# A hybrid retention and sliding-window block on one core: other orders for odd and even head pairs in attention, and a slab's weights prepared over 11 steps instead of 7

## The chip, the core and the metric

One core of one Trainium2 chip runs the whole program in one launch. The metric is the device time in microseconds of one execution, taken as the median of three runs. All arithmetic is float32; large matrix products are made of three products each, of a rounded high half and the remainder (hi\*hi, lo\*hi, hi\*lo).

## The reference, cut to what matters

1024 tokens and 16 meta tokens of width 1024 go through one block: a normalization, one wide input projection (`w_in`), retention (4 heads), sliding-window attention (16 query heads, 4 key heads, width 64, window 128), two gated branch products, an output product, and a feed-forward part with squared ReLU. The attention, for each block of 128 tokens:

```python
keys = jnp.concatenate([k_meta, kn], axis=1)      # 16 meta keys + 2 blocks of 128
scores = einsum('bqhgd,bkhd->bhgqk', qn, keys) - slopes * dist
scores = jnp.where(valid, scores, -jnp.inf)
m = jnp.maximum(jnp.max(scores, axis=-1, keepdims=True), sink)
p = jnp.exp(scores - m)
probs = p / (jnp.sum(p, axis=-1, keepdims=True) + jnp.exp(sink - m))
out = einsum('bhgqk,bkhd->bqhgd', probs, vals)
```

## The kernel before, in words

Every engine has its own program, written out by hand: the order of the lines is the order in which the engine issues, and semaphores tie the engines together. The change lies in the attention stage, from about 495 to 735 us.

**Steps and pairs.** The 8 token blocks of 128 with 16 heads each make 64 pairs of heads (`NPAIR`; pair T is block T//8, heads 2(T%8) and 2(T%8)+1). The stage has 68 steps T. A pair passes through the engines like this:

- TensorE, step T: the scores of pair T (`scores`, L1529), the last thing of its step.
- VectorE, step T: `top` writes the sinks (L2941) and makes one reduction for each of the two heads, which adds the distances and takes the extreme (L2945, into PR and NM).
- ScalarE, step T: `weigh`, an exponential for each head with its sum (L2170).
- VectorE, step T: `inverse`, the reciprocal of the sums (L2978, RC).
- GpSimd, step T+1: the normalization, PR times RC, one instruction for each head (L1102).
- SP, step T+1: `copy_p`, a DMA from PR to PW (L841).
- TensorE, step T+3 (`LAG`): `transpose_p`, into banks 4 and 6 (L1543, L1546), just ahead of the scores of pair T+3.
- ScalarE, step T+3: `take_p`, the high half PTH (L2147) and, in odd pairs, the part of the meta keys PTM (L2149). VectorE, step T+3: `lo_p`, the low halves (L2953, L2957).

Two pairs make a group G. `values(G)` (L1561, L1565) runs on TensorE in the odd step 2G+5, ahead of that step's transposes. ScalarE evicts its result in the same step (`take_y`, L2155, into YA). SP then copies the upper half of YA to RT by two DMAs (L857), in step 2G+5, behind `copy_p`. GpSimd adds the lower half by two accumulating DMAs (L1118) in step 2G+7, after it has waited on `yc_done` for SP's two copies to have landed.

**Beside that**, in every step TensorE makes two or three gate steps (`gate_step`): eight k-tiles for each of eight outputs of a slab of `w_in`. The weights of a slab are eight tiles; for each, ScalarE makes the high half (`split_hi`, L1768), VectorE the low half (`split_lo`, L2412), and SP loads the raw tile. `new_slabs(T)` tells which tiles of the next slab are split in step T: those that belong to the gate steps i of that step. For slabs 4 and 5 the eight tiles go with gate steps 56 to 63 of the slab before. ScalarE evicts a gate through tanh (L2025); from gate 16 on VectorE multiplies (L2973).

**The next block.** Every 8 steps VectorE and ScalarE prepare the next block's queries and keys: `normed_q` and `normed_kn` in steps with T%8 = 0, `hi_q`/`lo_q` at 2, `hi_kn`/`lo_kn` at 3, `hi_v`/`lo_v` at 5; TensorE transposes them (L1578, L1586) and `take_next_q` (L2115) and `take_next_k` (L2913) evict them.

**Orders within a step, before the change.** VectorE: `take_next_k`, `top`, `lo_p`, preparation of the next block, `gated`, one split, `inverse`, the other splits. ScalarE: tanh, `take_p`, `take_y` (odd steps), preparation, `take_next_q`, up to two splits, `weigh`, the other splits. GpSimd: normalization of pair T-1, reload of the distances DT (T%8 = 1), load of KV (T%8 = 4), and in odd steps the two adds L1118. SP: `copy_p(T-1)`, in odd steps the two copies L857, then loads of weights and stores of gates. All four wait in the order of their programs: a wait holds everything behind it.

Of the kernel before, what the change touches and what calls it, by code (L numbers as in the profile page):

```python
# [10 lines left out]
ALU = mybir.AluOpType  # L11
# [6 lines left out]
T = 1024  # L18
NB = T // P
# [55 lines left out]
NPAIR = 8 * NB  # L75
# [78 lines left out]
ST_SLAB = ((1, 4), (2, 3), (5, 6))  # L154
X1, XT2, XT4, ZS, XT6 = 0, 4, 8, 12, 16
XT_AT = {2: XT2, 4: XT4, 6: XT6}
QUAD = {2: 0, 3: 3, 4: 2, 5: 1}


def new_slabs(T):  # L160

    out = []
    for i in gate_steps(T):
        slab, k = SLAB_D + i // 64, i % 64
        if 56 <= k < 60 or k >= 60 and slab + 1 < SLAB_E:
            out.append((slab + 1, k - 56))
        elif k >= 62:
            out.append((slab + 1, k - 58))
    return out
# [65 lines left out]
def build(nc, x, meta, g_mix, w_in, g_ret, g_q, g_k, sinks, w_ret, w_swa, w_out, g_mlp, w_up, w_down,  # L235
          c_ident, c_mask, c_cols, c_dist, x_ch, g_ch, out):
    with ExitStack() as ctx:
# [180 lines left out]

        def y_place(G, par):

            n, g = G // 4, G % 4
            return RT[par * HD:(par + 1) * HD, g // 2, n, (g % 2) * 256:(g % 2 + 1) * 256]\
                .rearrange("p (r t) -> p r t", r=2)
# [5 lines left out]
        def y_part(G, half, par):  # L429

            return y_tile(G)[half * HD:(half + 1) * HD, :].rearrange("p (r a t) -> p r a t", r=2, a=2)[:, :, par, :]
# [531 lines left out]
        def _(pool):  # L963
# [130 lines left out]
            load_kv(3)  # L1094
            load_sq(NB - 1)
            for T in range(STEPS + 2):
                if 1 <= T <= NPAIR:
                    b = (T - 1) % 3
                    pool.wait_ge(rc_rdy, T)
                    for hl in range(2):  # L1100
                        keys = PR[:, b, pr_keys((T - 1) // 8, hl)]
                        pr = pool.tensor_scalar(keys, keys, RC[:, b, hl:hl + 1], None,  # L1102
                                                ALU.mult)
                    pr.then_inc(pn_rdy, 1)
                if T % 8 == 1 and 2 <= T // 8 + 1 < NB:
                    n = T // 8 + 1
                    pool.wait_ge(nm_rdy, HS * (n - 1))
                    pool.dma_start(DT[:, n % 2, :], c_dist[n]).then_inc(dt_full[n % 2], 16)
                if T % 8 == 4 and 2 <= T // 8 < 6:
                    n = T // 8 - 2  # L1110
                    pool.wait_ge(pv_full, 4 * (n + 2))
                    pool.wait_ge(qf_rdy, n + 2)
                    load_kv(n + NKV)
                if T >= LAG + 4 and T % 2 == 1:
                    G = (T - LAG - 4) // 2
                    pool.wait_ge(yc_done[G % 2], 32 * (G // 2 + 1) + (16 if G % 2 else PL0))
                    for par in range(2):
                        pool.dma_start(y_place(G, par), y_part(G, 1, par), accum_op=ALU.add)\  # L1118
                            .then_inc(yf_done[G % 2], 16)

            pool.wait_ge(gst_done[0], 16 * (8 + NAHEAD // 2))
            pool.wait_ge(gst_done[1], 16 * (8 + NAHEAD // 2))
# [636 lines left out]
        def _(act):  # L1759
# [414 lines left out]
            for T in range(STEPS):  # L2174
                for i in gate_steps(T):
                    if i % 8 == 7:
                        c = i // 8
                        if c >= NAHEAD + 2:
                            act.wait_ge(gat_done[c % 2], 16 * ((c - NAHEAD) // 2))
                        g = tanh_gate(ACT_D + c, c % 8, 8 + min(c, NAHEAD + c % 2) // 2)  # L2180
                        g.then_inc(a_free if c < 16 else th_rdy, 1)
                if LAG <= T < NPAIR + LAG:
                    take_p(T - LAG)
                if T >= LAG + 2 and T % 2 == 1:
                    take_y((T - LAG - 2) // 2)
                if T % 8 == 2 and T // 8 + 1 < NB:
                    hi_q(T // 8 + 1)
                if T % 8 == 3 and T // 8 + 1 < NB:
                    hi_kn(T // 8 + 1)
                if T % 8 == 5 and T // 8 + 1 < NB:  # L2190
                    hi_v(T // 8 + 1).then_inc(qh_rdy, 1)
                if T in NEXT_Q:
                    take_next_q(*NEXT_Q[T])
                if T > NPAIR + 1:
                    for slab, k in new_slabs(T):
                        split_hi(slab, k)
                if NPAIR + 1 <= T < NPAIR + 3:
                    act.wait_ge(sc_full, HS * NB)
                    for b in range(4):
                        hi_ys(b, T - NPAIR - 1)  # L2200
                splits = new_slabs(T) if T <= NPAIR + 1 else []
                for slab, k in splits[:2]:
                    split_hi(slab, k)
                if T < NPAIR:
                    weigh(T)
                for slab, k in splits[2:]:
                    split_hi(slab, k)


# [195 lines left out]
        def _(dve):  # L2405
# [570 lines left out]
            def inverse(T):  # L2976
                dve.wait_ge(e_rdy, T + 1)
                dve.reciprocal(RC[:, T % 3, :], RS[:, T % 3, :]).then_inc(rc_rdy, 1)  # L2978

            for T in range(STEPS):  # L2980
                if T in NEXT_K:
                    take_next_k(*NEXT_K[T])
                if T < NPAIR:
                    top(T)
                if LAG <= T < NPAIR + LAG:
                    lo_p(T - LAG)
                if T == NPAIR + 2:
                    gated(T - 1)
                    for slab, k in new_slabs(T - 1):
                        split_lo(slab, k)  # L2990
                if T > NPAIR + 1:
                    for slab, k in new_slabs(T):
                        split_lo(slab, k)
                if NPAIR + 1 <= T < NPAIR + 3:
                    for b in range(4):
                        lo_ys(4 * (T - NPAIR - 1) + b, b, T - NPAIR - 1)
                splits = new_slabs(T) if T <= NPAIR else []
                if T % 8 == 0 and T // 8 + 1 < NB:
                    normed_q(T // 8 + 1)
                    for slab, k in splits[:1]:  # L3000
                        split_lo(slab, k)
                    inverse(T)
                    normed_kn(T // 8 + 1)
                    splits = splits[1:]
                if T % 8 == 2 and T // 8 + 1 < NB:
                    lo_q(T // 8 + 1)
                if T % 8 == 3 and T // 8 + 1 < NB:
                    lo_kn(T // 8 + 1)
                if T % 8 == 5 and T // 8 + 1 < NB:
                    lo_v(T // 8 + 1).then_inc(ql_rdy, 1)  # L3010
                if T != NPAIR + 1:
                    gated(T)
                for slab, k in splits[:1]:
                    split_lo(slab, k)
                if T < NPAIR and not (T % 8 == 0 and T // 8 + 1 < NB):
                    inverse(T)
                for slab, k in splits[1:]:
                    split_lo(slab, k)
# [380 lines left out]
```

## Time and profile before

| | |
|---|---|
| runs | 1621.65 us median of 3 (1620.79 to 1626.78) |
| the profiled execution | 1623.07 us, of which the span from the first to the last instruction is 1621.3 |
| TensorE busy | 1603.1 us, 99% of the span |
| VectorE, ScalarE, GpSimd busy | 66%, 48%, 25% of the span |

In the profile PE is TensorE's products, PEld its weight loads, DVE is VectorE, ACT ScalarE, POOL GpSimd, SP SyncE. Busy time of GpSimd includes the time in which it issues its DMAs. `out<-in` are the names of tiles, `L` a line of the kernel. Idle time of an engine is put down to what ended it; "issue" means that the profile names nothing. The granted clock (PEclk) is 1.00 at TensorE's upper level.

### The profile page before, as it was taken

How to read it: one execution, taken by the hardware profiler on the slowest of the kernel's cores; microseconds unless marked ns; L12 is line 12 of the kernel's file. 1: busy time of each engine (PE TensorE's matmuls, PEld its weight loads, DVE VectorE, ACT ScalarE, POOL GpSimd, SP SyncE). 2: the span in 40 equal slices, each digit the busy share in tenths (PEclk: the TensorE clock that was granted, in tenths of full speed). 3: DMA queues.
4: the chain of work that ended last, by engine and by line, in shares of the span. 5: the costliest groups of instructions: out<-in, count | busy, mean ns of one | idle time of the engine just before them, and what ended most of it. 6: DMA issues, size and time to landing. Idle time of an engine off the chain costs nothing.

```text
span 1621.3 us, 22775 instructions
## 1 busy us (share of the span) xinstructions
PE 1603.1 (99%) x7942; PEld 1335.2 (82%) x7942; DVE 1062.5 (66%) x2063; ACT 781.8 (48%) x1615; POOL 406.4 (25%) x584
## 2 busy tenths in 40 slices
PE   9999999999999999999999999999999999999999
PEld 7888888888888787878888888888888888888887
DVE  7984556666566778766564438876666656766675
ACT  6733244455456778772222126655555544444442
POOL 0111011121135888874221000121111222100000
PEclk9999999999999999999999999999999999999999
DMA  8533323265344575667553223354444389733452
GB/s 296 180 102 117 111 104 104 97 215 207 136 154 135 160 182 149 178 163 244 168 197 113 72 66 117 121 178 156 150 143 145 121 306 365 244 98 98 148 183 92
DMA packets 132113, 255.95 MB, mean 158 GB/s; under 512 B 15024, under 2 KB 52320, under 8 KB 132000
## 3 DMA queue, kind: packets, MB, share of 16 engines
q1 hardware_dynamic: 88304, 135.89, 26.4%
q0 software_dynamic: 43408, 118.48, 22.3%
q8 instruction: 64, 1.05, 0.3%
q14 instruction: 49, 0.40, 0.1%
q10 hardware_dynamic: 288, 0.14, 0.0%
HBM read 159.67 MB, written 69.47 MB: 141 GB/s over the span
## 4 chain that ended last, share of the span: by engine, by line
PE 93%; POOL 2%; DVE 2%; DMA 1%; ACT 1%; issue 1%; DVEq 0%; ACTq 0%
PE bank L1226 29%; PE bank L1231 29%; PE bank L1230 29%; POOL PR L1102 2%; PE bank L1529 1%; PE bank L1561 1%; PE bank L1543 1%; DMA PW<-PR 1%; POOL RT L1118 1%; PE bank L1269 0%; PE bank L1661 0%; PE bank L1445 0%; PE bank L1611 0%; DVE WL L2412 0%; PE bank L1578 0%
## 5 line engine op out<-in xcount | busy, mean ns | idle before, releaser
L1226 PE MATMUL bank<-WH,ADH 128*128 128x512 f32 x448 | 174.3, 389 | 0.0
L1230 PE MATMUL bank<-WH,ADL 128*128 128x512 f32 x448 | 174.3, 389 | 0.0
L1231 PE MATMUL bank<-WL,ADH 128*128 128x512 f32 x448 | 174.3, 389 | 0.0
L1102 POOL TENSOR_SCALAR PR<-PR,RC 128x272 f32<-128x272 f32 (+1 forms) x128 | 142.9, 1349 | 36.7 <-DVE RC L2978 36.7
L2338 ACT CAST ADH<-ARAW 128x512 fp32r<-128x512 f32 x112 | 69.6, 621 | 170.9 <-PE bank L1231 156.8
L3234 DVE TENSOR_TENSOR ADL<-ARAW,ADH 128x512 fp32r<-128x512 f32 x112 | 77.5, 692 | 97.0 <-ACT ADH L2338 97.0
L1226 PE MATMUL bank<-HN,WH 128*128 128x512 f32 x344 | 138.0, 401 | 0.0
L1231 PE MATMUL bank<-HN,WH 128*128 128x512 f32 x344 | 135.9, 395 | 0.0
L1230 PE MATMUL bank<-HN,WL 128*128 128x512 f32 x344 | 135.7, 394 | 0.0
L1226 PE MATMUL bank<-SOPH,WH 128*128 128x512 f32 x256 | 99.8, 390 | 0.0
L1231 PE MATMUL bank<-SOPL,WH 128*128 128x512 f32 x256 | 99.6, 389 | 0.0
L1230 PE MATMUL bank<-SOPH,WL 128*128 128x512 f32 x256 | 99.6, 389 | 0.0
L1231 PEld LDWEIGHTS bank<-WL,ADH 128*128 128x128 f32 x448 | 84.1, 188 | 17.6
L1226 PEld LDWEIGHTS bank<-WH,ADH 128*128 128x128 f32 x448 | 84.1, 188 | 17.4
L1230 PEld LDWEIGHTS bank<-WH,ADL 128*128 128x128 f32 x448 | 84.1, 188 | 17.4
L2304 ACT CAST WH<-XS 128x512 fp32r<-128x512 f32 x64 | 39.1, 616 | 87.6 <-DVE XS L3201 45.4
L1231 PEld LDWEIGHTS bank<-HN,WH 128*128 128x128 f32 x344 | 65.3, 190 | 14.5
L2945 DVE CUSTOM_DVE_ANT_0 PR<-bank,DT,NSK 128x272 f32<-128x272 f32 (+1 forms) x128 | 56.8, 482 | 29.0 <-PE bank L1529 28.6
L1226 PE MATMUL bank<-A,WH 128*128 128x512 f32 x192 | 74.9, 390 | 0.0
L1231 PE MATMUL bank<-A,WH 128*128 128x512 f32 x192 | 74.7, 389 | 0.0
L1230 PE MATMUL bank<-A,WL 128*128 128x512 f32 x192 | 74.7, 389 | 0.0
L1226 PE MATMUL bank<-WH,SHI 128*128 128x512 f32 x192 | 74.7, 389 | 0.0
(392 smaller groups left out, 4327.2 us busy)
## 6 DMA issues: line engine op xcount, KB each, us to landing
ARAW<-uop SPq DMA_DIRECT2D x112, 256.0 KB, 3.4
uop<-US POOLq DMA_DIRECT2D x64, 256.0 KB, 2.9
WRAW<-in_w_up SPq DMA_DIRECT2D x15, 1024.0 KB, 6.2
PW<-PR SPq DMA_DIRECT2D x56, 272.0 KB, 2.6
RAW<-in_w_in SPq DMA_DIRECT2D x52, 256.0 KB, 4.4
uop<-UA POOLq DMA_DIRECT2D x48, 256.0 KB, 3.2
proj<-SA POOLq DMA_DIRECT2D x36, 256.0 KB, 2.3
RT<-proj POOLq DMA_DIRECT2D x8, 1024.0 KB, 7.2
```

The lines of the kernel that those rows point to most:

```text
L1102: pr = pool.tensor_scalar(keys, keys, RC[:, b, hl:hl + 1], None, ALU.mult)
L1118: pool.dma_start(y_place(G, par), y_part(G, 1, par), accum_op=ALU.add)\
L1226: mm = pe.matmul(bank, ahi, bhi, start=first, stop=False, skip_group_check=onto)
L1230: pe.matmul(bank, alo, bhi, start=False, stop=False, skip_group_check=onto)
L1231: return pe.matmul(bank, ahi, blo, start=False, stop=last, skip_group_check=onto)
L1529: mm = pe.matmul(B[2 + hl][:, 0:NKEY if n else NKEY0], QT[:, 2 * p + hl, :], KTS[:, part, g, keys_of(n, hl)], start=part == 0, stop=part == 1)
L1543: pe.transpose(B[4][:, c * P:(c + 1) * P].bitcast(F32R), PW[:, b, key:key + P], IDR[:, :])
L1561: pe.matmul(B[7][:, :], v, tile[:, sl, :, :].rearrange("p h t -> p (h t)"), start=opens, stop=True, skip_group_check=not opens)
L2304: act.copy(WH[:, wslot(q), :].rearrange("p (k n) -> p k n", k=4), up_src(f, t)).then_inc(uw_hi, 1)
L2338: act.copy(ADH[:, n % 4, :], ARAW[:, n % 4, :]).then_inc(da_hi, 1)
L2945: dve.tensor_tensor_reduce(PR[:, T % 3, pr_keys(n, hl)], B[2 + hl][:, 0:NKEY if n else NKEY0], DT[:, n % 2, keys_of(n, hl)], -SLOPES[hh], ...
L3234: dve.tensor_tensor(ADL[:, n % 4, :], ARAW[:, n % 4, :], ADH[:, n % 4, :].bitcast(F32), ALU.subtract)\
```

## The change

Four edits. `new_slabs` takes the eight tiles of slabs 4 and 5 with gate steps 57, 58, 60, 61, 63, 64, 66 and 68, the last three of which lie in the slab's own first gate steps. GpSimd issues the two adds of odd steps ahead of the normalization. ScalarE makes `weigh` in odd steps ahead of `take_y` and after `take_next_q`, with the splits behind; in even steps one split instead of two goes ahead of `weigh`. VectorE makes `lo_p` ahead of `top` in even steps, and `inverse` right behind `lo_p` in odd steps.

```diff
--- before.py
+++ after.py
@@ -154,6 +154,7 @@
 ST_SLAB = ((1, 4), (2, 3), (5, 6))
 X1, XT2, XT4, ZS, XT6 = 0, 4, 8, 12, 16
 XT_AT = {2: XT2, 4: XT4, 6: XT6}
+SPLIT_AT = (57, 58, 60, 61, 63, 64, 66, 68)
 QUAD = {2: 0, 3: 3, 4: 2, 5: 1}
 
 
@@ -162,7 +163,12 @@
     out = []
     for i in gate_steps(T):
         slab, k = SLAB_D + i // 64, i % 64
-        if 56 <= k < 60 or k >= 60 and slab + 1 < SLAB_E:
+        if slab > SLAB_D and k + 64 in SPLIT_AT:
+            out.append((slab, SPLIT_AT.index(k + 64)))
+        if slab + 1 < SLAB_E:
+            if k in SPLIT_AT:
+                out.append((slab + 1, SPLIT_AT.index(k)))
+        elif 56 <= k < 60:
             out.append((slab + 1, k - 56))
         elif k >= 62:
             out.append((slab + 1, k - 58))
@@ -1094,6 +1100,12 @@
             load_kv(3)
             load_sq(NB - 1)
             for T in range(STEPS + 2):
+                if T >= LAG + 4 and T % 2 == 1:
+                    G = (T - LAG - 4) // 2
+                    pool.wait_ge(yc_done[G % 2], 32 * (G // 2 + 1) + (16 if G % 2 else PL0))
+                    for par in range(2):
+                        pool.dma_start(y_place(G, par), y_part(G, 1, par), accum_op=ALU.add)\
+                            .then_inc(yf_done[G % 2], 16)
                 if 1 <= T <= NPAIR:
                     b = (T - 1) % 3
                     pool.wait_ge(rc_rdy, T)
@@ -1111,12 +1123,6 @@
                     pool.wait_ge(pv_full, 4 * (n + 2))
                     pool.wait_ge(qf_rdy, n + 2)
                     load_kv(n + NKV)
-                if T >= LAG + 4 and T % 2 == 1:
-                    G = (T - LAG - 4) // 2
-                    pool.wait_ge(yc_done[G % 2], 32 * (G // 2 + 1) + (16 if G % 2 else PL0))
-                    for par in range(2):
-                        pool.dma_start(y_place(G, par), y_part(G, 1, par), accum_op=ALU.add)\
-                            .then_inc(yf_done[G % 2], 16)
 
             pool.wait_ge(gst_done[0], 16 * (8 + NAHEAD // 2))
             pool.wait_ge(gst_done[1], 16 * (8 + NAHEAD // 2))
@@ -2181,15 +2187,20 @@
                         g.then_inc(a_free if c < 16 else th_rdy, 1)
                 if LAG <= T < NPAIR + LAG:
                     take_p(T - LAG)
-                if T >= LAG + 2 and T % 2 == 1:
-                    take_y((T - LAG - 2) // 2)
+                if T % 2 == 1:
+                    if T in NEXT_Q:
+                        take_next_q(*NEXT_Q[T])
+                    if T < NPAIR:
+                        weigh(T)
+                    if T >= LAG + 2:
+                        take_y((T - LAG - 2) // 2)
                 if T % 8 == 2 and T // 8 + 1 < NB:
                     hi_q(T // 8 + 1)
                 if T % 8 == 3 and T // 8 + 1 < NB:
                     hi_kn(T // 8 + 1)
                 if T % 8 == 5 and T // 8 + 1 < NB:
                     hi_v(T // 8 + 1).then_inc(qh_rdy, 1)
-                if T in NEXT_Q:
+                if T in NEXT_Q and T % 2 == 0:
                     take_next_q(*NEXT_Q[T])
                 if T > NPAIR + 1:
                     for slab, k in new_slabs(T):
@@ -2199,11 +2210,11 @@
                     for b in range(4):
                         hi_ys(b, T - NPAIR - 1)
                 splits = new_slabs(T) if T <= NPAIR + 1 else []
-                for slab, k in splits[:2]:
+                for slab, k in splits[:1]:
                     split_hi(slab, k)
-                if T < NPAIR:
+                if T < NPAIR and T % 2 == 0:
                     weigh(T)
-                for slab, k in splits[2:]:
+                for slab, k in splits[1:]:
                     split_hi(slab, k)
 
 
@@ -2980,10 +2991,12 @@
             for T in range(STEPS):
                 if T in NEXT_K:
                     take_next_k(*NEXT_K[T])
-                if T < NPAIR:
+                if T < NPAIR and T % 2 == 1:
                     top(T)
                 if LAG <= T < NPAIR + LAG:
                     lo_p(T - LAG)
+                if T < NPAIR and T % 2 == 0:
+                    top(T)
                 if T == NPAIR + 2:
                     gated(T - 1)
                     for slab, k in new_slabs(T - 1):
@@ -2995,6 +3008,8 @@
                     for b in range(4):
                         lo_ys(4 * (T - NPAIR - 1) + b, b, T - NPAIR - 1)
                 splits = new_slabs(T) if T <= NPAIR else []
+                if T < NPAIR and T % 2 == 1:
+                    inverse(T)
                 if T % 8 == 0 and T // 8 + 1 < NB:
                     normed_q(T // 8 + 1)
                     for slab, k in splits[:1]:
@@ -3012,7 +3027,7 @@
                     gated(T)
                 for slab, k in splits[:1]:
                     split_lo(slab, k)
-                if T < NPAIR and not (T % 8 == 0 and T // 8 + 1 < NB):
+                if T < NPAIR and T % 2 == 0 and not (T % 8 == 0 and T // 8 + 1 < NB):
                     inverse(T)
                 for slab, k in splits[1:]:
                     split_lo(slab, k)
```

## Rows read from the trace of the kernel before

**Rows 1.** The page: engines busy; the chain that ended last, by engine.

```profile
PE 1603.1 (99%) x7942; PEld 1335.2 (82%) x7942; DVE 1062.5 (66%) x2063; ACT 781.8 (48%) x1615; POOL 406.4 (25%) x584
...
PE 93%; POOL 2%; DVE 2%; DMA 1%; ACT 1%; issue 1%; DVEq 0%; ACTq 0%
```

**Rows 2.** Attention by stretch: us, busy us of each engine (count), PEclk, DMA.

```profile
520.00:535.00 15.00, 12.10 (x66) 9.95 (x65) 14.46 (x42) 13.71 (x36) 12.89 (x13) 0.90 0.60 154
...
603.40:634.00 30.60, 27.89 (x181) 23.89 (x179) 25.50 (x77) 23.91 (x65) 26.20 (x28) 1.00 0.60 157
...
715.00:735.00 20.00, 18.13 (x88) 14.66 (x87) 15.19 (x29) 15.97 (x34) 9.98 (x11) 0.91 0.56 135
sum 240.00, PE 229.34 PEld 192.72 DVE 187.52 ACT 176.84 POOL 193.24; mean PE 38.22 PEld 32.12 DVE 31.25 ACT 29.47 POOL 32.21
```

**Rows 3.** What TensorE waited for in attention: us in total, times, longest.

```profile
PE bank L1561 <- issue: 5.2, 7, 2.1
PE bank L1543 <- DMA PW<-PR: 2.4, 4, 1.9
PE bank L1543 <- DVE PTL L2953: 2.4, 2, 1.8
```

**Rows 4.** Groups, 495 to 740: count | busy us, mean ns | idle before.

```profile
L1102 POOL TENSOR_SCALAR PR<-PR,RC 128x272 f32<-128x272 f32 (+1 forms) x128 | 142.9, 1349 | 36.7 <-DVE RC L2978 36.7
L1118 POOL DMA_DIRECT2D RT<-YA x64 | 71.1, 1397 | 10.0 <-DMA RT<-YA 10.0
L2170 ACT ACTIVATE PR<-PR,NM 128x273 f32<-128x273 f32 (+1 forms) x128 | 64.3, 508 | 5.9 <-DVE NM L2945 5.7
...
L2155 ACT COPY YA<-bank 128x512 f32<-128x512 f32 x32 | 19.0, 592 | 1.6 <-DMA RT<-YA 1.0 <-PE bank L1565 0.6
...
L2412 DVE TENSOR_TENSOR WL<-RAW,WH 128x512 fp32r<-128x512 f32 x16 | 10.6, 681 | 0.1
```

**Rows 5.** Timeline, VectorE and TensorE: start, us, engine, line [idle before <-releaser].

```profile
524.14 0.50 DVE L2945 CUSTOM_DVE_ANT_0 PR<-bank,DT,NSK 128x272 f32<-128x272 f32 x1
...
524.98 0.42 DVE L2953 TENSOR_TENSOR PTL<-bank,PTH 128x256 fp32r<-128x256 f32 x1
...
525.50 0.47 PE L1561 MATMUL bank<-PTH,KVR 128*128 128x512 f32 x1 [1.14 <-issue]
...
530.02 0.68 DVE L2953 TENSOR_TENSOR PTL<-bank,PTH 128x512 fp32r<-128x512 f32 x1
...
530.85 0.33 PE L1543 MATMUL bank<-IDR,PW 128*128 128x128 f32 x2 [1.76 <-DVE PTL L2953]
```

**Rows 6.** Timeline of GpSimd in attention.

```profile
535.42 1.91 POOL L1102 TENSOR_SCALAR PR<-PR,RC 128x272 f32<-128x272 f32 x2 [0.83 <-DVE RC L2978]
...
551.17 2.00 POOL L1102 TENSOR_SCALAR PR<-PR,RC 128x272 f32<-128x272 f32 x2 [2.66 <-DVE RC L2978]
...
553.75 2.04 POOL L1118 DMA_DIRECT2D RT<-YA  x2
555.02 2.72 POOL L1102 TENSOR_SCALAR PR<-PR,RC 128x272 f32<-128x272 f32 x2
...
714.87 1.91 POOL L1102 TENSOR_SCALAR PR<-PR,RC 128x272 f32<-128x272 f32 x2 [0.68 <-DVE RC L2978]
...
721.84 2.02 POOL L1118 DMA_DIRECT2D RT<-YA  x2 [1.16 <-DMA RT<-YA]
```

**Rows 7.** Timeline of SP's DMA issues.

```profile
553.20 0.51 SPq L841 DMA_DIRECT2D PW<-PR  x1
553.76 1.31 SPq L857 DMA_DIRECT2D RT<-YA  x2
```

**Rows 8.** The line of SP's first-half copies, YA to RT.

```profile
DMA to landing us min/median/max: 2.0/3.2/4.3
```

**Rows 9.** The tile PW: landing of the copies of a normalized pair.

```profile
DMA to landing us min/median/max: 1.9/2.5/4.8
```

**Rows 10.** Timeline of TensorE: transposes of pair 16.

```profile
557.78 0.46 PE L1543 MATMUL bank<-IDR,PW 128*128 128x128 f32 x4
```

## The prediction

> **What bounds the kernel now.** First the page: TensorE is busy 99% of the span and holds 93% of the chain that ended last [rows 1], so only time in which TensorE waits can be won, and anything that makes it wait is lost in full. The table by stretch shows where it waits: in attention (495 to 735 us) it is busy 229.34 of 240 us, so 10.66 us idle; 2.9 of them lie in 520 to 535 and 2.7 in 603 to 634, and in the first of these and in the last stretch the granted clock averages 0.90 and 0.91 [rows 2], that is, part of them ran at the lower level, 1.2 GHz. The list of waits names three kinds: the value products L1561 (5.2 us), transposes of probabilities behind the copy PR to PW (2.4, of which 1.9 is the last one) and behind VectorE's L2953 (2.4) [rows 3]. The timeline shows the cause of the first kind, which the list calls "issue": L2953 runs from 524.98 to 525.40, the value product starts at 525.50 after 1.14 idle; and the transposes at 530.85 follow L2953 at 530.02+0.68 [rows 5]. GpSimd, off the chain, is nearly full: 193 of 240 us [rows 2].
>
> **Part 1: a slab's tiles over 11 gate steps.** No work is added: 16 tiles of slabs 4 and 5, each a VectorE subtraction of 0.68 [rows 4] and its ScalarE cast. From the index arithmetic, slab 4's tiles fall 2, 3, 2, 1 on steps 9 to 12 now, and 1, 2, 1, 2, 1, 1 on steps 9 to 14 after; slab 5's 3, 2, 2, 1 on 37 to 40 become 2, 1, 1, 2, 1, 1 on 37 to 42. Tile 7 of slab 4 is split at step 14 and read at step 15, so TensorE doesn't wait for it while VectorE is less than a step late. In SP's queue one load (slab 4's tile 7) moves from step 9 to 10, four steps ahead of its use. At step 10 one subtraction less stands ahead of the next step's work: 0.7 us of a 1.76 us wait [rows 4, 5].
>
> **Part 2: VectorE.** In even steps the low half (L2953, L2957) goes ahead of the two reductions. At step 10 these took 524.14 to 524.98, so the value product could start 0.84 earlier [rows 5]; the 5.2 us of L1561 waits [rows 3] are the bound of the gain. The price: the reductions of an even pair, and the exponentials and the reciprocal behind them, come later by L2953 and L2957, about 0.7+0.4, and VectorE then waits for ScalarE ahead of the reciprocal. In odd steps the reciprocal goes ahead of the splits and the next block's preparation, so these wait behind it.
>
> **Part 3: ScalarE.** In odd steps the exponentials (weigh) go ahead of the eviction YA (0.59 [rows 4]), of the next block's casts and of the split. They wait for VectorE's reductions, and what used to fill that wait is now queued behind it; then VectorE's split waits for ScalarE's. The eviction comes later by the wait for the reductions and two exponentials of 0.51 [rows 4], but SP's copy of it waits for a normalization anyway (part 4). Parts 1 to 3 by themselves: at best the 5.2+2.4 of [rows 3] and the lower clock in 520 to 535 (0.10 of 15 us, 1.5), together 9; at worst a loss of about the same size, if VectorE's new waits put its low halves as much later as the order puts them earlier. I take 0, because part 4 makes TensorE wait anyway and the two don't add up.
>
> **Part 4: GpSimd, the deciding one.** In odd steps the two adds RT<-YA (L1118) now go ahead of the normalization of the even pair (L1102). The adds wait until SP's copy of the same group's first half has landed. SP issues that copy in the odd step before, behind the copy PR to PW of the even pair before, which waits for that pair's normalization. So a circle closes that isn't there now: normalization of even pair e ends, SP issues its copy, then the two first-half copies; they land; GpSimd issues two adds; only then it normalizes pair e+2. Behind the waiting add on GpSimd stand that normalization and the reload of DT; SP's copy and, three steps after the scores, TensorE's transposes wait for it. Today the normalization goes first, so a late landing holds nothing.
>
> What the circle takes, from rows. Pair 16's normalization ends at 551.17+2.00 = 553.17 [rows 6]; SP's copy goes out at 553.20 and the pair of first-half copies from 553.76 for 1.31, so the second starts some 1.28 after the end [rows 7]. A first-half copy lands 2.0 / 3.2 / 4.3 us after its issue (least, median, most) [rows 8]. From the first add to the end of the normalization behind it: 553.75 to 555.02+2.72, 3.99 [rows 6]. Together 1.28+2.0+3.99 = 7.27 at the least and 8.47 with the median. The one place where the add stood directly behind the landing gives more: pair 62 ends at 714.87+1.91 = 716.78, the add starts at 721.84 with its wait ended by that DMA, 5.06 later [rows 6]; with 3.99 that is 9.05. Against it: the pace now. Pair 12 ends at 537.33 and pair 62 at 716.78 [rows 6], 25 turns in 179.45, 7.18 each. Even the least is longer than that, and the slack is used once: pair 16 is normalized at 553.17, its copy lands in 2.5 [rows 9], its transposes start at 557.78 [rows 10], so some 2 us.
>
> I take 7.9 for a turn: today the adds go out at 553.75 and the first-half copies at 553.76, side by side [rows 6, 7]; in the new order the adds are issued 4 us ahead of the end of the normalization, so the copies should land sooner than the median of today: 2.6, half way between 2.0 and 3.2. The ends of 7.27 and 9.05 stay for the range.
>
> The Trainium skill (DMA: Bandwidth & Descriptors, Queues, rings and completion order) says that a completion's increment lands only after all earlier writes of that DMA engine, over all its queues. By it the copies would lose the whole delay once the adds are ahead (2.0, a turn of 7.27); without it they would keep the 3.2 and a turn would be 8.47, some 14 us above the sum below. No run here shows which.
>
> **Sum.** 25 turns of 7.9 are 197.5, so +18.0. The ends cancel about: the circle starts up before pair 12 (a microsecond or two later there), and the last pair's normalization has no add (2.0 [rows 6]) ahead of it. Parts 1 to 3: 0. The profiled execution took 1623.07 (span 1621.3 and 1.8 around it): 1641. That execution is 1.4 above the median of the three runs, 1621.65, so against the median 1640.
>
> **The rivals.** (a) The circle doesn't decide, and parts 1 to 3 do what their order aims at: low halves in time, the peak of splits spread. Then the 9 us of part 3 go, plus some of the last wait: 1613, faster. It needs a turn of at most 7.18, so copies landing within 1.9 of their issue; the least seen is 2.0 [rows 8]. For it speaks that GpSimd's idle time lies ahead of even pairs (2.66 at 551.17 [rows 6]), where the adds would fit if landed. 0.09. (b) The circle just about keeps the pace: 7.27 to 7.5 a turn, +2 to +8, against which some removed waits stand: about 1625, no difference. The skill's rule above, taken alone, leads here. 0.14. (c) The copies land as late as now: 9.05 a turn, 226.3 for 25, +46.8: 1668. The median of today's landings lies half way there. 0.12. A lower TensorE clock after the new waits would lengthen work inside the wait for the circle, so I give it no price of its own.
>
> **How the numbers follow.** The forecast, a turn of 7.5 to 8.5, has 0.65: +8 to +33, its own range 1630 to 1655. The range of 1621 to 1663 leaves out (a) and most of (c). About 0.5% (8.1 us) is what a measurement of this kernel tells from no change: faster 0.09 is (a), same 0.14 is (b), slower 0.77 is the rest.
>
> **What would show it.** Right: GpSimd's time ahead of L1118 becomes the largest idle time of the engine, put down to DMA RT<-YA (10.0 at three places now [rows 4]); even normalizations end 7.5 to 8.5 apart; TensorE's waits at the transposes become about 1 us for every second pair, put down to PW<-PR; L1561 nearly leaves the list. Wrong: adds that start without a wait, or turns of 7.2 or less; then (a) holds. If turns are long but GpSimd waits for the reciprocal instead, it is part 2, and the late even reductions, that I under-priced.

## The result and the profile after

The changed kernel takes 1655.8 us (median of 4 runs, 1651.88 to 1660.59) against 1621.55 for the kernel before (4 runs): a ratio of 1.0206 with a 95% interval of 1.0171 to 1.0240, 34 us slower. Its profiled execution took 1660.59 (span 1658.8), 37.5 above that of before, and is the slowest of the four; the sums below go against it.

The page of the changed kernel first: engines, the chain by engine, and the groups of GpSimd's normalizations (L1114, before L1102) and adds (L1107, before L1118).

```profile
PE 1613.2 (97%) x7942; PEld 1345.5 (81%) x7942; DVE 1066.8 (64%) x2063; ACT 785.6 (47%) x1615; POOL 415.4 (25%) x584
...
PE 83%; POOL 6%; DMA 5%; DVE 2%; SPq 2%; issue 1%; ACT 1%; DVEq 0%; ACTq 0%; POOLq 0%
...
L1114 POOL TENSOR_SCALAR PR<-PR,RC 128x272 f32<-128x272 f32 (+1 forms) x128 | 151.1, 1649 | 16.6 <-DVE RC L2989 16.6
...
L1107 POOL DMA_DIRECT2D RT<-YA x64 | 64.9, 1205 | 59.1 <-DMA RT<-YA 58.8
```

Against [rows 1], TensorE's share of the chain that ended last fell from 93 to 83%, and GpSimd, DMA and SP's queue, which held 3% together and none of it SP's, now hold 13%. GpSimd's time ahead of the adds grew from 10.0 [rows 4] to 59.1, nearly all put down to the landing of RT<-YA, while its wait for the reciprocal fell from 36.7 [rows 4] to 16.6.

What TensorE waited for from 495 to 780 in the changed kernel (us in total, times, longest), one line of ScalarE's waits there, and the windows of attention:

```profile
PE bank L1549 <- DMA PW<-PR: 27.2, 20, 3.6
PE bank L1232 <- DVE WL L2423: 6.6, 4, 3.5
PE bank L1567 <- issue: 1.7, 3, 0.8
PE bank L1549 <- DVE PTL L2964: 1.5, 3, 0.7
```

```profile
ACT PR L2176 <- DVE NM L2956: 50.1, 58, 4.0
```

```profile
525.00:535.00 10.00, 5.80 (x26) 4.81 (x26) 7.25 (x20) 5.79 (x16) 9.46 (x10) 0.66 0.68 177
...
495.00:735.00 240.00, 208.75 (x1236) 177.76 (x1234) 167.38 (x534) 155.80 (x428) 180.42 (x183) 0.94 0.53 137
```

The four waits add up to 37.0, against 10.0 in [rows 3]: 27.0 of the 37.5. The transposes' wait for PW (L1549, before L1543) makes up 24.8 of that; the wait for weight tiles (WL) is new; the value products (L1567, before L1561) nearly left the list, 5.2 to 1.7. The rest is a longer busy time of TensorE, 1613.2 against 1603.1 with the same 7942 instructions: the granted clock of attention fell to 0.94, and in 525 to 535, where TensorE was busy 5.80 of 10 us around a long wait, it averaged 0.66, so part of that stretch ran at the lower level, 1.2 GHz. So of 37.5 us, 27 are waits and 10 a longer busy time, put down here to the lower clock around them: all of the growth lies in products issued between about 480 and 680 us, where the long waits are. ScalarE's exponentials waited 50.1 us for the reductions, where they waited 5.7 [rows 4].

One turn of the circle, in the timelines of GpSimd and of SP in the changed kernel (start, us):

```profile
573.84 2.04 POOL L1107 DMA_DIRECT2D RT<-YA  x2 [0.25 <-issue]
575.14 4.57 POOL L1114 TENSOR_SCALAR PR<-PR,RC 128x272 f32<-128x272 f32 x4
581.46 2.02 POOL L1107 DMA_DIRECT2D RT<-YA  x2 [1.75 <-DMA RT<-YA]
582.75 2.68 POOL L1114 TENSOR_SCALAR PR<-PR,RC 128x272 f32<-128x272 f32 x2
```

```profile
577.88 0.51 SPq L847 DMA_DIRECT2D PW<-PR  x1
578.43 1.31 SPq L863 DMA_DIRECT2D RT<-YA  x2
```

The four instructions from 575.14 are two normalizations, of an even pair and of the odd pair behind it. SP's copy of the first goes out at 577.88, the first-half copies from 578.43, and GpSimd stands at the add until 581.46: 7.62 after the add before. That is a turn in which nothing is late. Over attention the adds ahead of pairs 12 and 62 give the pace:

```profile
538.55 2.03 POOL L1107 DMA_DIRECT2D RT<-YA  x2 [1.12 <-DMA RT<-YA]
...
753.83 2.02 POOL L1107 DMA_DIRECT2D RT<-YA  x2 [1.84 <-DMA RT<-YA]
```

215.28 for 25 turns, 8.61 each; before it was 7.18 [rows 6]. Two turns stand out, 11.31 (pair 14 to 16) and 12.51 (pair 42 to 44). In the second the trace of the changed kernel shows VectorE, TensorE, SP and GpSimd:

```profile
666.82 1.22 DVE L2899 TENSOR_TENSOR QST<-QNF,QST 128x1024 fp32r<-128x1024 f32 x1
667.95 0.68 DVE L2423 TENSOR_TENSOR WL<-RAW,WH 128x512 fp32r<-128x512 f32 x1
```

```profile
668.69 0.80 PE L1232 MATMUL bank<-HN,WH 128*128 128x512 f32 x1 [3.52 <-DVE WL L2423]
```

```profile
673.15 0.50 SPq L847 DMA_DIRECT2D PW<-PR  x1
675.91 1.31 SPq L863 DMA_DIRECT2D RT<-YA  x2
```

```profile
668.82 2.22 POOL L1114 TENSOR_SCALAR PR<-PR,RC 128x272 f32<-128x272 f32 x2
675.71 2.25 POOL L1114 TENSOR_SCALAR PR<-PR,RC 128x272 f32<-128x272 f32 x2 [4.67 <-DVE RC L2989]
```

TensorE stands 3.52 us for tile 7 of slab 5, whose low half comes behind the reductions and the next block's QST in step 42. Everything of step 43 is then late, and the first-half copies go out at 675.91, 4.87 after the normalization of pair 42 ended at 671.04, where 0.58 is the rule. Of that, 2.1 pass before SP's copy goes out at 673.15 (by the program it also waits for the transposes of pair 40), and then the first-half copies wait for ScalarE's eviction, behind the exponentials.

### The profile page after: what moved, and what is told of

It is laid out like the page before. It is cut to its first block, busy times and chain, and to the rows that moved or that the text cites. A ratio compares the mean times of both kernels' runs of the same rounds, so it can differ in the third digit from the quotient of the medians.

```text
span 1658.8 us, 22775 instructions
## 1 busy us (share of the span) xinstructions
PE 1613.2 (97%) x7942; PEld 1345.5 (81%) x7942; DVE 1066.8 (64%) x2063; ACT 785.6 (47%) x1615; POOL 415.4 (25%) x584
## 4 chain that ended last, share of the span: by engine, by line
PE 83%; POOL 6%; DMA 5%; DVE 2%; SPq 2%; issue 1%; ACT 1%; DVEq 0%; ACTq 0%; POOLq 0%
PE bank L1232 27%; PE bank L1237 27%; PE bank L1236 27%; DMA RT<-YA 3%; POOL PR L1114 3%; POOL RT L1107 3%; SPq L863 1%; DMA PW<-PR 1%; SPq L847 1%; PE bank L1275 0%; PE bank L1667 0%; PE bank L1451 0%; PE bank L1617 0%; ACT PR L2176 0%; DVE PR L2956 0%
## 5 line engine op out<-in xcount | busy, mean ns | idle before, releaser
L1114 POOL TENSOR_SCALAR PR<-PR,RC 128x272 f32<-128x272 f32 (+1 forms) x128 | 151.1, 1649 | 16.6 <-DVE RC L2989 16.6
L1237 PEld LDWEIGHTS bank<-WL,ADH 128*128 128x128 f32 x448 | 84.1, 188 | 17.3
L2176 ACT ACTIVATE PR<-PR,NM 128x273 f32<-128x273 f32 (+1 forms) x128 | 64.3, 504 | 50.3 <-DVE NM L2956 50.1
L1232 PEld LDWEIGHTS bank<-HN,WH 128*128 128x128 f32 x344 | 66.1, 192 | 18.9 <-DVE WL L2423 8.2
L2315 ACT CAST WH<-XS 128x512 fp32r<-128x512 f32 x64 | 39.1, 616 | 87.6 <-DVE XS L3216 45.4
L1107 POOL DMA_DIRECT2D RT<-YA x64 | 64.9, 1205 | 59.1 <-DMA RT<-YA 58.8
L1237 PEld LDWEIGHTS bank<-HN,WH 128*128 128x128 f32 x344 | 66.1, 192 | 14.8
L1232 PE MATMUL bank<-A,WH 128*128 128x512 f32 x192 | 74.9, 390 | 0.0
L1236 PEld LDWEIGHTS bank<-HN,WL 128*128 128x128 f32 x344 | 66.3, 193 | 10.3
```

Source lines behind the costliest of these rows:

```text
L1232: mm = pe.matmul(bank, ahi, bhi, start=first, stop=False, skip_group_check=onto)
L1236: pe.matmul(bank, alo, bhi, start=False, stop=False, skip_group_check=onto)
L1237: return pe.matmul(bank, ahi, blo, start=False, stop=last, skip_group_check=onto)
L2176: e = act.activation(part, part, ACT.Exp, scale=-1.0, bias=NM[:, T % 3, hl:hl + 1], accum_out=RS[:, T % 3, hl:hl + 1])
L2315: act.copy(WH[:, wslot(q), :].rearrange("p (k n) -> p k n", k=4), up_src(f, t)).then_inc(uw_hi, 1)
```

## The experiments

The runs came in three batches, each on one chip with the kernel before beside it, at 1622.2 (runs 1, 2, 3, 6), 1621.65 (7 to 10) and 1620.74 us (4, 5, 11, 12). A figure with a plus is a run's median less that of the kernel before in its batch, and runs are set against each other by these; the whole change is +34.3. All waits are counted from 495 to 780.

**1. The changed kernel with GpSimd's old order** (parts 1 to 3 alone).

```diff
             for T in range(STEPS + 2):
-                if T >= LAG + 4 and T % 2 == 1:
-                    ...
                 if 1 <= T <= NPAIR:
...
                     load_kv(n + NKV)
+                if T >= LAG + 4 and T % 2 == 1:
+                    ...
```

> The changed kernel with GpSimd's old order: in odd steps the adds RT<-YA go behind the normalization again; parts 1 to 3 stay. Theory (the circle: normalization, SP's first-half copies, their landing, adds, next even normalization): the whole loss goes, 1612 to 1626, even normalizations 7.0 to 7.4 apart, GpSimd's wait for DMA RT<-YA back to about 10 us at three places at the end. Rival (the new orders of VectorE and ScalarE and the late tiles make the loss, GpSimd only waits along): 1640 or more.

Measured: 1635.03, ratio 1.0074 (1.0059 to 1.0089), +12.8. TensorE's waits in this run:

```profile
PE bank L1232 <- DVE WL L2423: 8.7, 7, 3.5
PE bank L1549 <- DVE PTL L2964: 4.4, 5, 1.8
PE bank L1549 <- DMA PW<-PR: 4.3, 7, 1.7
PE bank L1567 <- issue: 1.9, 2, 1.1
```

The waits for PW went from 27.2 to 4.3, so those are GpSimd's. But the time lies between the two expectations: parts 1 to 3 don't cost nothing. The weight tiles alone take 8.7, more than the value products give back (5.2 to 1.9).

**2. The kernel before with GpSimd's new order** (part 4 alone).

```diff
             for T in range(STEPS + 2):
+                if T >= LAG + 4 and T % 2 == 1:
+                    ...
                 if 1 <= T <= NPAIR:
...
                     load_kv(n + NKV)
-                if T >= LAG + 4 and T % 2 == 1:
-                    ...
```

> The kernel before with GpSimd's new order alone. Theory of the circle: nearly the whole loss is here, 1640 to 1658, even normalizations 8.0 to 8.6 apart, some 55 us of GpSimd's waits put down to DMA RT<-YA. Rival (VectorE, ScalarE, late tiles): 1617 to 1627, since their orders are the old ones.

Measured: 1648.48, ratio 1.0163 (1.0148 to 1.0178), +26.3. GpSimd's and TensorE's waits for the two transfers of the circle, the landing of the first-half copies (L857), and the adds ahead of pairs 12 and 62:

```profile
POOL RT L1101 <- DMA RT<-YA: 58.2, 28, 4.7
```

```profile
PE bank L1543 <- DMA PW<-PR: 25.7, 25, 2.2
```

```profile
DMA to landing us min/median/max: 2.0/2.1/4.8
```

```profile
538.59 2.03 POOL L1101 DMA_DIRECT2D RT<-YA  x2 [1.75 <-DMA RT<-YA]
...
744.73 2.02 POOL L1101 DMA_DIRECT2D RT<-YA  x2 [1.83 <-DMA RT<-YA]
```

206.14 for 25 turns: 8.25 each. With VectorE, ScalarE and the splits as before, this is the circle by itself. The mean of its parts over the 25 turns, from the trace: 1.25 from the end of the even normalization to the second copy's issue, 2.56 to its landing, 0.34 from the landing to the start of the add, 1.30 to the normalization behind it and 2.79 for that. The landing is 2.04 to 2.08 in 15 turns and 2.64 to 4.84 in ten. The 26.3 and the 12.8 of the first run make 39.1, against 34.3 for the whole change: about 5 lie under each other.

**3. The changed kernel with SP's first-half copies ahead of the copy PR to PW** of the same step.

```diff
-                if 1 <= T < NPAIR + 1:
-                    copy_p(T - 1)
                 if T >= LAG + 2 and T % 2 == 1:
                     ...
+                if 1 <= T < NPAIR + 1:
+                    copy_p(T - 1)
```

> The changed kernel, but SP issues the first-half copies of an odd step ahead of its copy PR to PW, so they no longer wait for the normalization of that step: the circle is cut, GpSimd keeps the new order. Theory of the circle: adds start nearly without a wait and the time falls by 20 us or more, to 1612 to 1635; the upper part of it, if the copy of the even pair is now held up by the eviction, which stands behind the exponentials. Rival: no change against the changed kernel, 1650 to 1660.

Measured: 1645.09, ratio 1.0137 (1.0120 to 1.0154), +22.9, 11.4 less than the changed kernel. GpSimd's wait:

```profile
POOL RT L1107 <- DMA RT<-YA: 41.4, 27, 5.4
```

The time lies between the two expectations: it fell, but by less than the 20 named. The wait shrank by 17 of 59 us and didn't go. The copies no longer need the even normalization, but they still need the eviction YA, which part 3 put behind the exponentials in ScalarE's odd steps. Whether that is the rest is what the next two runs test, each with SP's new order.

**4. SP's new order on the kernel before with GpSimd's new order**: that of the second run, where ScalarE's eviction is early. The edit is the diff of the third run on top of the second's.

> The kernel before with GpSimd's new order, as in the run with the adds first alone (1648.5), and on SP the first-half copies ahead of the copy PR to PW of the same step, so that they no longer stand behind the normalization of the even pair. ScalarE's eviction is early here, as in the kernel before. Theory (the circle): it is open now, the adds find their copies landed, GpSimd's waits for RT<-YA fall from 58 us to under 15, a turn is 7.2 to 7.4, and the time is 1620 to 1630. Rival (adds ahead of a normalization are late by themselves, 2 us of work ahead of each even pair, or SP's new order delays the copies to PW as much): 1638 to 1650, with turns near 8.

Measured: 1620.31, ratio 0.9997 (0.9988 to 1.0006): as the kernel before, 26.7 less than the second run. GpSimd's wait in this run, and one of its adds:

```profile
POOL RT L1101 <- DMA RT<-YA: 15.9, 11, 5.2
```

```profile
575.14 2.00 POOL L1101 DMA_DIRECT2D RT<-YA  x2
```

The wait is 15.9 (the expectation said under 15) and the pace 7.18, as before the change. The adds stand ahead of the normalizations as in the second run and cost nothing, like the one at 575.14, which starts without a wait. So it is the circle that costs, through the place of two copies in SP's queue, and not the adds' place on GpSimd as such. SP's new order alone on the kernel before was not run; TensorE's waits there are 10.0 in all [rows 3], so what it gains by itself could hide some 10 us of a cost, not 26.

**5. The changed kernel with SP's new order and the eviction ahead of the exponentials.** The diff of the third run, and on ScalarE:

```diff
+                    if T >= LAG + 2:
+                        take_y((T - LAG - 2) // 2)
                     if T < NPAIR:
                         weigh(T)
-                    if T >= LAG + 2:
-                        take_y((T - LAG - 2) // 2)
```

> The changed kernel with the first-half copies ahead of the copy PR to PW on SP, and ScalarE's eviction YA ahead of the exponentials in odd steps. With SP's order alone it took 1645.1 and GpSimd still waited 41 us for RT<-YA. Theory (what is left of the circle there runs over ScalarE: exponentials, eviction, copy): the wait falls under 20 us, and the time to 1630 to 1637, that of the changed kernel with the adds last (1635.0). Rival (the rest is landing time or other traffic): 1642 or more, the wait above 30.

Measured: 1627.32, ratio 1.0039 (1.0025 to 1.0052), +6.6, 16.3 less than the third run and 27.7 less than the changed kernel. The waits that were at stake:

```profile
POOL RT L1107 <- DMA RT<-YA: 16.4, 13, 5.4
```

```profile
PE bank L1232 <- DVE WL L2423: 7.0, 6, 3.5
```

The rest of the circle did run over ScalarE: the wait fell from 41.4 to 16.4, and the time is below the expected range. What still stands above the kernel before, 6.6, was not taken apart: the waits for weight tiles, 7.0, are the largest left, but TensorE's four waits come to 12.9, only 2.9 more than in [rows 3].

**6. The changed kernel with the old splits** (without part 1).

```diff
-SPLIT_AT = (57, 58, 60, 61, 63, 64, 66, 68)
...
+        if 56 <= k < 60 or k >= 60 and slab + 1 < SLAB_E:
```

> The changed kernel with the old places of the splits (7 gate steps), all else changed. In the changed kernel's profile TensorE waits 6.6 us, four times, for low halves of weight tiles (WL), and the two turns around them are 11.3 and 12.5 us long instead of about 8.3. If the spread splits make these: TensorE's waits for WL vanish and the time falls by 5 to 8 us to 1647 to 1651. If the circle alone sets the pace and hides them: 1653 to 1658.

Measured: 1649.55, ratio 1.0168 (1.0153 to 1.0183), +27.4, 6.9 less than the changed kernel. The waits for WL are gone from TensorE's list; those for PW are 29.5 in place of 27.2. Part 1 costs some 7 us within the change. What is left of the change, parts 2 to 4, is 1.1 above part 4 alone (26.3, in the same batch), no more than the noise: behind the circle parts 2 and 3 cost nothing that can be told.

**7 to 10. One part at a time on the kernel before.** Part 1 alone (the splits):

```diff
+SPLIT_AT = (57, 58, 60, 61, 63, 64, 66, 68)
...
```

> The kernel before with the 11-step splits alone (part 1). Parts 1 to 3 together gave +12.8 without the new GpSimd order, and taking part 1 out of the changed kernel gave 6.2 back. Theory: the late weight tiles need ScalarE's new order as well (the split behind the exponentials and the eviction), so part 1 alone is within 3 us of the kernel before, and TensorE shows less than 2 us of waits for WL. Rival: the later tiles are late by themselves; then 4 to 8 us slower, with waits for WL of 3 us or more at the gate products of tiles 6 and 7.

Measured: 1625.47, ratio 1.0026 (1.0016 to 1.0036), +3.8. TensorE's waits for the tiles, then VectorE and TensorE at step 42 in this run:

```profile
PE bank L1232 <- DVE WL L2418: 5.8, 3, 3.2
```

```profile
643.52 0.68 DVE L2959 TENSOR_TENSOR PTL<-bank,PTH 128x512 fp32r<-128x512 f32 x1
644.24 0.41 DVE L2963 TENSOR_TENSOR PTM<-bank,PTM 32x256 fp32r<-32x256 f32 x1
644.68 1.23 DVE L2894 TENSOR_TENSOR QST<-QNF,QST 128x1024 fp32r<-128x1024 f32 x1
645.83 0.68 DVE L2418 TENSOR_TENSOR WL<-RAW,WH 128x512 fp32r<-128x512 f32 x1
```

```profile
646.56 0.50 PE L1232 MATMUL bank<-HN,WH 128*128 128x512 f32 x1 [3.19 <-DVE WL L2418]
```

The time is just under the rival's 4 to 8, and the theory that the late tiles need ScalarE's new order is refuted: they are late by themselves. The three waits are for tile 7 of either slab (1.97 and 3.19), split one step ahead of its use, and for tile 5 of slab 5 (0.60), split two steps ahead. In the step that splits tile 7 VectorE still has the low halves and QST to do, 2.3 us, when TensorE already wants the tile: it had waited 3.19 when the split ended.

Part 2 alone (VectorE):

```diff
-                if T < NPAIR:
+                if T < NPAIR and T % 2 == 1:
                     top(T)
                 ...
+                if T < NPAIR and T % 2 == 0:
+                    top(T)
...
+                if T < NPAIR and T % 2 == 1:
+                    inverse(T)
...
```

> The kernel before with VectorE's new orders alone (part 2). Theory: the low halves come earlier in even steps, the waits before the value products (5.2 us, put down to issue) nearly go, and nothing else waits: 3 to 8 us faster, 1614 to 1619. Rival: the even pairs' reductions come later, so the exponentials, the reciprocal and GpSimd's normalization do; then GpSimd's wait for the reciprocal (36.7 now) grows by 10 or more, and the time is 0 to 8 us longer.

Measured: 1625.98, ratio 1.0028 (1.0018 to 1.0038), +4.3. TensorE's waits:

```profile
PE bank L1543 <- DVE PTL L2953: 7.2, 8, 2.6
PE bank L1561 <- issue: 4.6, 4, 2.2
PE bank L1543 <- DMA PW<-PR: 3.0, 8, 0.7
```

The gain at the value products is 0.6 (5.2 to 4.6), and the transposes lose 4.8 behind the low halves of the probabilities (2.4 to 7.2). The time is the rival's; GpSimd's wait for the reciprocal grew by 3.6 only (36.7 to 40.3 on the page), so what the rival named as the way isn't it: it is VectorE's own low half, later in odd steps, which all eight of these waits are for.

Part 3 alone (ScalarE), the hunks of the change for that engine without the others:

```diff
+                if T % 2 == 1:
+                    if T in NEXT_Q:
+                        take_next_q(*NEXT_Q[T])
+                    if T < NPAIR:
+                        weigh(T)
+                    if T >= LAG + 2:
+                        take_y((T - LAG - 2) // 2)
...
```

> The kernel before with ScalarE's new orders alone (part 3). Theory: the exponentials of odd pairs, now ahead of the eviction, the casts and the split, wait for the reductions as in the changed kernel (50 us for VectorE's NM instead of 5.7 over attention), and the work behind them is late: 4 to 10 us slower. Rival: ScalarE has room, and waiting early costs nothing: within 3 us of the kernel before.

Measured: 1626.1, ratio 1.0030 (1.0019 to 1.0042), +4.4. ScalarE waited 17.3 us for the reductions, not the 50 expected, and TensorE 7.9 us at the value products and 4.6 for PW:

```profile
PE bank L1561 <- issue: 7.9, 9, 2.6
PE bank L1543 <- DMA PW<-PR: 4.6, 7, 2.6
```

Parts 2 and 3 together, both diffs:

> The kernel before with VectorE's and ScalarE's new orders, old splits and old GpSimd order (parts 2 and 3). Theory: of the +12.8 of parts 1 to 3 the splits are 6, so this is 5 to 8 us slower than the kernel before, and TensorE doesn't wait for weight tiles. Rival: the two orders were meant to fit together and cost nothing or gain; then 1613 to 1624, and the whole +12.8 comes from part 1 on top of them.

Measured: 1626.49, ratio 1.0026 (1.0015 to 1.0037), +4.8, a little under the expected 5 to 8. Here ScalarE waits 57.5 us for the reductions, as in the changed kernel, and the time is that of either part alone. So ScalarE's long wait isn't what costs. With part 1 on top it is the 12.8 of the first run, so the splits cost 3.8 alone, 7 within the change, and 8 on top of parts 2 and 3.

**11. The kernel before with tiles split at least two steps ahead of their use.**

```diff
+SPLIT_AT = (57, 58, 60, 61, 62, 63, 64, 66)
...
```

> The kernel before with slab 4's and 5's tiles spread over steps 9 to 13 and 37 to 41, 1, 2, 2, 2, 1 and 2, 1, 2, 2, 1 of them, each at least two steps ahead of the step that reads it; in the change's splits, which alone took 1625.5, the last tile is read one step after its split. Theory (VectorE is nearly a step behind TensorE, so a tile split one step ahead is late): the waits for WL (5.8 us at three places) go, the waits at the value products of step 10 stay small, and the time is 1617 to 1622. Rival (VectorE's other work is shifted by the spread, whatever the lead): 1624 to 1627, with waits of TensorE at other places.

Measured: 1620.29, ratio 0.9993 (0.9985 to 1.0002): 0.5 less than the kernel before in its batch, which is within what can be told apart, and 4.3 less than part 1 alone. TensorE's waits:

```profile
PE bank L1567 <- issue: 3.6, 8, 1.3
PE bank L1549 <- DMA PW<-PR: 3.4, 2, 1.9
PE bank L1549 <- DVE PTL L2959: 1.2, 1, 1.2
```

No wait for WL is left. The spread over five steps takes 1.6 off the value products' wait and 1.2 off the transposes', and 1.0 comes back at PW: 1.8, a tenth of a per cent.

**12. The changed kernel with the same tiles.** The diff of the last run in place of the change's own splits.

> The changed kernel with the tiles at least two steps ahead of their use, as in the run with that alone on the kernel before. Theory: the waits for WL (6.6 us) go and the two long turns (11.3 and 12.5) shorten; with the splits of the kernel before it took 1649.6, so 1646 to 1651 here. Rival (the long turns come from late evictions and the circle alone): 1653 or more.

Measured: 1652.95, ratio 1.0199 (1.0185 to 1.0213), +32.2, a hair under the rival's 1653. TensorE's waits:

```profile
PE bank L1549 <- DMA PW<-PR: 30.0, 24, 3.2
...
PE bank L1232 <- DVE WL L2423: 0.6, 1, 0.6
```

The waits for tiles fell from 6.6 to 0.6 and the two long turns are gone (the longest is 9.55), as the theory had it; but the waits for PW rose by 2.8 and those for the low halves from 1.5 to 2.9, and the pace is still 8.41. While the circle sets the pace, some two thirds of what is taken off at the tiles come back elsewhere. Why the old splits do better here (+27.4) than these was not tried.

No version tried beats the kernel before by more than can be measured. The fourth and the eleventh run equal it; both edits together were not run.

## Why the prediction was right

**The side and the cause** were right. The predicted 1640 fell 16 short of 1655.8, inside the range of 1621 to 1663, but just above the 1630 to 1655 that the forecast gave itself; the loss is nearly twice the +18 of the sum. Of the 16, 8.3 are the turn and 8.0 are parts 1 to 3 on top of it, put at 0. That both errors together stayed inside is owed to the wide range, drawn for late landings and not for these parts; that much was luck. The signs that were named as showing it right are there: GpSimd's time ahead of the adds is its largest in attention, put down to RT<-YA (59.1); even normalizations are 8.61 apart, a little over the top of the named 7.5 to 8.5; the transposes' waits for PW are 27.2 over 20 places; the value products nearly left the list. The second and the fourth run show the circle itself: closed +26.3, opened by two copies' place on SP nothing.

**The turn, 7.9.** Mis-sized, against 8.25 with part 4 alone. Its terms were 1.28 for the issue, 2.6 for the landing and 3.99 from the add on; they measured 1.25, 2.56 and 4.09. Not in the sum were the 0.34 from the landing to the start of the waiting add. The 25 turns took 206.14 where 197.5 were predicted, 8.6 more, and the second run is 8.3 above the predicted +18. The row that could have told was there: the 5.06 of [rows 6] held issue, landing and this step together.

**The landing, 2.6** half way between 2.0 and 3.2: right as a mean, but no turn had it as its rule. The copies land in 2.04 to 2.08 in 15 turns of 25, and late, up to 4.84, in the others. In five of the ten late ones GpSimd had issued the reload of DT 2 us before. In the other five, and in the latest of all (4.84, with a reload too), the trace's DMA records show a packet of 16 KB on an instruction queue (q8), 0.88 to 1.50 us long, that starts between the copy's issue and its landing; in none of the 15 early turns does one. Of the eleven late landings in the same turns of the changed kernel, six have such a packet and the other five the reload. No run was made to test either cause. The median of all first-half copies fell from 3.2 [rows 8] to 2.1 once the adds were no longer issued beside them. In the kernel before itself, 56 copies with an add issued within 1.5 us land in a median of 3.2 and the other 8 in 2.2. The Trainium skill (DMA: Bandwidth & Descriptors, Queues, rings and completion order), by which an increment waits for all earlier writes of that DMA engine over all its queues, agrees with this fall; that the copies merely shared the engines with the adds would look the same, and no run tells these apart. Taken alone the rule led to rival (b), about 1625, since the late turns and the 0.34 aren't in it.

**Parts 1 to 3: "I take 0, because part 4 makes TensorE wait anyway and the two don't add up".** Wrong twice. Alone they cost 12.8, more than the 9 taken as the worst; and on top of the circle they cost 8.0 (34.3 less 26.3). The reason given holds for parts 2 and 3, which cost 4.8 alone and 1.1 behind the circle (sixth run against the second). It fails for part 1: 3.8 alone, 6.9 within the change. The turn of pair 42 shows how: a late tile puts the scores off, and the circle starts its next turn from there.

**Part 1: "TensorE doesn't wait for it while VectorE is less than a step late".** This is the step that failed: its condition was taken as given. VectorE is about a step late as a rule, since its step begins with reductions of scores that TensorE makes in the same step, and the splits stand at the end. Tile 7, split at step 14 and read at step 15, was late by 1.97 in the seventh run and its fellow of slab 5 by 3.19; with all tiles split two steps ahead or more, none was late on the kernel before (eleventh run). The difference is 4.3 us. Two steps are not safe everywhere: tile 5 of slab 5 was late by 0.60 in the seventh run, and tile 6 of slab 4, behind ScalarE's new order, by 1.21 in the changed kernel.

**Part 2**: the bound of the gain, 5.2, was named, and 0.6 of it came. The price at the transposes, 4.8, was described (VectorE's new waits put its low halves later) and not priced apart; the tenth run shows +4.8 for parts 2 and 3, inside the range of 9 either way.

**Part 3: "the eviction comes later ..., but SP's copy of it waits for a normalization anyway".** True in the plain turns, where the copies follow SP's copy by 0.55. It fails where TensorE was held up: in the turn of pair 42 the copies follow SP's copy by 2.76. And with the normalization out of the way (third run) GpSimd still waited 41.4 us, of which the earlier eviction of the fifth run took 25.0.

**The clock** got no price of its own. TensorE's busy time grew by 10.1 us with the same instructions, in stretches at the lower level around the long waits. Part of it lies inside turns that the circle sets, as was said; no run separates it.

**The rivals**: (a) is refuted by the first two runs, for parts 1 to 3 gain nothing and the circle decides. (b), 7.27 to 7.5 a turn, lies just under the shortest turn measured with part 4 alone, 7.54; (c), 9.05, was reached in four turns of those 25, the late landings.

## What to carry to other kernels

Before moving an instruction ahead of another on a queue, follow what it waits for back through every queue until either the chain ends or it comes to the instruction just overtaken; in the second case a circle closes. Where it is longer than the turn so far, as 8.25 was against 7.18, its length sets the pace. It can be opened on another queue than the one that was changed, here by two copies' place on SP. Count deadlines in the consumer's time: work at the end of a step, on an engine that starts its step from the other's results, can be a step later than its index says. Of two changes that are to "hide" behind a third loss one did and one added to it (parts 2 and 3, and part 1); a run of each alone and a run of the whole without it tell which.

## What was not expected of the hardware

A DMA on GpSimd's queue that waits for a landing starts 0.29 us after it at the least, 0.34 in the mean of 25 turns. And the same 64 copies by SP land in a median of 2.1 us instead of 3.2 when no accumulating DMAs are issued at the same moment, with the same least value, 2.0.
